# One block for all stages, and the experts' low parts on VectorE

## The diff under test

The 18 stages no longer open blocks; each returns its programs for TensorE, VectorE and ScalarE, and one block runs them one after the other on each engine. What a stage needed from the barrier it now waits for by name. SyncE and GpSimd run one loop over the whole stream. In `lru_in` each of eight pairs of sigmoids signals for itself, and `qkv` starts its first eight units on those signals. In the experts' stage (all but its first three tiles) VectorE makes the whole low part in one instruction of 2048 columns and GpSimd none; the copy of the hidden block to its high part moves from VectorE to ScalarE. The prologue keeps its own block.

```diff
@@ -164,47 +168,55 @@
                 body(n, n % RING, (n + ADA_TILES) // RING, n - t0)
 
 
-        lo_half = ctx.enter_context(nc.semaphore("lo_half"))
+        lo_dve = ctx.enter_context(nc.semaphore("lo_dve"))
         SHARED, SHARED_END = FIRST["experts"][0] + RING, FIRST["experts"][1]
-        HALF = TILE // 2
+        BY_DVE = SHARED_END - SHARED
 
         def ranges(t0, t1):
 
             cuts = [t0, min(max(SHARED, t0), t1), min(max(SHARED_END, t0), t1), t1]
-            return [(cuts[i], cuts[i + 1], i == 1) for i in range(3) if cuts[i] < cuts[i + 1]]
+            return [(cuts[i], cuts[i + 1], i) for i in range(3) if cuts[i] < cuts[i + 1]]
+
+        def pool_count(n):
+
+            return n + 1 - (BY_DVE if isinstance(n, int) and n >= SHARED_END else 0)
 
         def load_tiles(sp, t0, t1):
-            for a, b, shared in ranges(t0 - RING, t1 - RING):
-                def load(m, slot, turn, _, shared=shared):
-
-                    pool_count, dve_count = sp.to_reg(m + 1), sp.to_reg(m - (SHARED - 1)) if shared else None
-                    sp.wait_ge(lo_done, pool_count)
-                    if shared:
-                        sp.wait_ge(lo_half, dve_count)
+            for a, b, part in ranges(t0 - RING, t1 - RING):
+                def load(m, slot, turn, _, part=part):
+
+                    if part == 1:
+                        sp.wait_ge(lo_dve, sp.to_reg(m - (SHARED - 1)))
+                    else:
+                        sp.wait_ge(lo_done, sp.to_reg(m + 1 - (BY_DVE if part == 2 else 0)))
                     sp.dma_start(raw[:, slot, :], stream[m + (ADA_TILES + RING)]).then_inc(landed[slot], 16)
                 each_tile(sp, a, b, load)
 
         def split_lo(pool, t0, t1):
-            for a, b, shared in ranges(t0, t1):
-                def lo(n, slot, turn, _, first=HALF if shared else 0):
+            for a, b, which in ranges(t0, t1):
+                if which == 1:
+                    continue
+
+                def lo(n, slot, turn, _):
                     pool.wait_ge(hi_done, n + 1)
-                    for c in range(first, TILE, PIECE):
+                    for c in range(0, TILE, PIECE):
                         part = slice(c, c + PIECE)
                         last = nc.gpsimd.tensor_tensor(wlo[:, slot, part], raw[:, slot, part],
                                                        whi[:, slot, part].bitcast(F32), ALU.subtract)
                     last.then_inc(lo_done, 1)
                 each_tile(pool, a, b, lo)
 
-        def split_half(dve, m, slot):
+        def split_dve(dve, m, slot):
 
             dve.wait_ge(hi_done, m + 1)
-            nc.vector.tensor_tensor(wlo[:, slot, 0:HALF], raw[:, slot, 0:HALF], whi[:, slot, 0:HALF].bitcast(F32),
-                                    ALU.subtract).then_inc(lo_half, 1)
+            nc.vector.tensor_tensor(wlo[:, slot, :], raw[:, slot, :], whi[:, slot, :].bitcast(F32),
+                                    ALU.subtract).then_inc(lo_dve, 1)
 
         def tile_ready(pe, n, shared=False):
-            pe.wait_ge(lo_done, n + 1)
             if shared:
-                pe.wait_ge(lo_half, n - (SHARED - 1))
+                pe.wait_ge(lo_dve, n - (SHARED - 1))
+            else:
+                pe.wait_ge(lo_done, pool_count(n))
 
         def split_hi(act, n, slot, turn):
 
...
@@ -547,31 +558,6 @@
 
             def ready(self, pe):
                 return lambda k: pe.wait_ge(xm_r.sem, self.x + k + 1)
-
-        def stage(t0, t1, tensor, vector, scalar):
-
-
-            with nc.Block(no_gpsimd_drain=True) as block:
-                @block.sync
-                def _(sp):
-                    load_tiles(sp, min(t0 + 2 * RING, TILES) if t0 else RING, min(t1 + 2 * RING, TILES))
-
-                @block.gpsimd
-                def _(pool):
-                    split_lo(pool, min(t0 + RING, TILES) if t0 else 0, min(t1 + RING, TILES))
-
-                @block.scalar
-                def _(act):
-                    scalar(act)
-
-                @block.vector
-                def _(dve):
-                    vector(dve)
-
-                @block.tensor
-                def _(pe):
-                    tensor(pe)
-
 
         params_in, silu_c_done, ada_used, row_done = sig("params_in"), sig("silu_c_done"), sig("ada_used"), sig("row_done")
...
                 back_end(n_items - 1)
 
             def scalar(act):
+                act.wait_ge(ml_evac.sem, 8)
                 act.dma_start(tmp[0:GATE_ROWS, 1:3, :].rearrange("p a b -> p (a b)"),
                               const_d[0:GATE_ROWS, CONST_AT["select"]:CONST_AT["slots"]]).then_inc(select_in.sem, 16)
                 act.wait_ge(cols_ready.sem, 1)
@@ -1259,6 +1252,8 @@
 
             def vector(dve):
                 run = linked(dve, vlink)
+                dve.wait_ge(conv_act.sem, 4)
+                dve.wait_ge(tile_used, t0)
                 run(nc.vector.tensor_copy(mq[0], q_raw))
                 run(nc.vector.tensor_tensor(mq[1], q_raw, mq[0].bitcast(F32), ALU.subtract))
                 dve.wait_ge(cols_turned.sem, 1)
@@ -1348,7 +1343,7 @@
                 norm(n_items - 1)
                 gated(n_items - 1)
 
-            stage(t0, t1, tensor, vector, scalar)
+            return Stage(tensor, vector, scalar)
...
@@ -1393,6 +1389,7 @@
 
             def scalar(act):
                 run = linked(act, slink)
+                act.wait_ge(affine.sem, b_affine)
                 rms.act(act)
                 act.wait_ge(lam_sum.sem, 1)
                 nc.scalar.activation(small[:, 44:46], ps(0)[:, 0:2], ACT.Exp).then_inc(scal_b.sem, 1)
@@ -1415,8 +1412,8 @@
                 act.wait_ge(gelu_out.sem, 4)
                 for kb in range(KD):
                     nc.scalar.activation(r8[:, kb, :], ps(kb)[:, 0:256], ACT.Sigmoid, bias=v("b_rg", kb))
-                    last = nc.scalar.activation(i8[:, kb, :], ps(kb)[:, 256:512], ACT.Sigmoid, bias=v("b_ig", kb))
-                last.then_inc(gates_done.sem, 1)
+                    nc.scalar.activation(i8[:, kb, :], ps(kb)[:, 256:512], ACT.Sigmoid, bias=v("b_ig", kb))\
+                        .then_inc(gates_done.sem, 1)
 
             def vector(dve):
                 run = linked(dve, vlink)
@@ -1455,9 +1452,9 @@
                     dve.wait_ge(gelu_act.sem, j + 1)
                     nc.vector.scalar_tensor_tensor(out=work[:, j, :], in0=work[:, 9, :], scalar=1.0, in1=ps(4 + j),
                                                    op0=ALU.add, op1=ALU.mult).then_inc(gelu_out.sem, 1)
-                dve.wait_ge(gates_done.sem, 1)
-
-            stage(t0, t1, tensor, vector, scalar)
+                dve.wait_ge(gates_done.sem, KD)
+
+            return Stage(tensor, vector, scalar)
 
         qkv_evac, lru_tanh, lru_ratio, lru_sqrt, lru_prod = (sig(n) for n in ("qkv_evac", "lru_tanh", "lru_ratio", "lru_sqrt",
                                                                             "lru_prod"))
@@ -1471,6 +1468,8 @@
                     n = t0 + u
                     if u >= 8:
                         pe.wait_ge(qkv_evac.sem, u - 7)
+                    else:
+                        pe.wait_ge(gates_done.sem, u + 1)
                     outs = [ps(u % 8)[:, b * 256:b * 256 + 256] for b in range(2)]
                     if u < 8:
                         c_unit(pe, n, n % RING, outs, lat)
@@ -1479,6 +1478,7 @@
 
             def scalar(act):
 
+                act.wait_ge(gates_done.sem, KD)
                 for kb in range(KD):
...
                 down(EXPERTS - 2, 0)
                 down(EXPERTS - 1, 1)
 
-            def half_after(dve, n, slot):
+            def dve_after(dve, n, slot):
 
                 if not (isinstance(n, int) and n + RING >= t1):
-                    split_half(dve, n + RING, slot)
+                    split_dve(dve, n + RING, slot)
 
             def dense_pe(pe):
...
                 last.then_inc(scattered.sem, 1)
 
             def sparse_act(act):
+                def rounded(e, b, j):
+                    act.wait_ge(sp_t.sem, e * 4 + (j + 1))
+                    nc.scalar.copy(xh[0][:, j, b * P:b * P + P], ps(2)[:, 0:P]).then_inc(sp_h.sem, 1)
+
                 def after(n, base, e):
                     split_next(act, n, base % RING, turn(base, e) if not isinstance(e, int) else (n + ADA_TILES) // RING)
 
@@ -2122,10 +2135,14 @@
                             act.wait_ge(sp_f.sem, e * 4 + (j - 1))
                         nc.scalar.activation(work[:, 10, (j % 2) * P:(j % 2) * P + P], ps(j % 2)[:, 0:P], ACT.Silu)\
                             .then_inc(sp_gate.sem, 1)
+                        if j >= 1:
+                            rounded(e, b, j - 1)
                         after(n, t0 + j if first else t0 - 2 + j, e)
                     if not first:
-                        for j in range(2):
-                            after(down_tile(e - 1, j), t0 + 8 + j, e - 1)
+                        after(down_tile(e - 1, 0), t0 + 8, e - 1)
+                    rounded(e, b, 3)
```

(151 more changed lines are left out.)

## The computation

```python
def hier_moe(h, w_rt_group, b_rt_group, w_rt_expert, b_rt_expert, w_e_gate, w_e_up, w_e_down):
    """Top-1 expert group, then top-2 experts inside that group; gated-MLP experts."""
    B, S, D = h.shape                     # 1, 256, 1024
    t = h.reshape(B * S, D)
...
    def expert_step(acc, params):
        wg, wu, wd, c = params            # 1024x512, 1024x512, 512x1024, weight of each token
        hid = jax.nn.silu(t @ wg) * (t @ wu)
        return acc + c[:, None] * (hid @ wd).astype(jnp.float32), None
    y, _ = lax.scan(expert_step, acc0, (w_e_gate, w_e_up, w_e_down, combine.T))
```

## The kernel as it stood

| | |
|---|---|
| time, median of 3 runs | 3460.91 us (3459.53 to 3462.19) |
| profiled execution | 3466.36 us, span 3464.6 us, mean granted clock 0.929 |
| busy: TensorE (PE), its weight loads (PEld) | 2943.9 us (85%), 2457.2 us (71%) |
| busy: VectorE (DVE), ScalarE (ACT), GpSimd (POOL) | 1536.9 us (44%), 1210.3 us (35%), 2032.8 us (59%) |
| moved by DMA | 500.09 MB, mean 144 GB/s |
| a 1 MB load of `raw`, issue to landing | 4.8 us, median of 470 |

### Its profile

The page is one execution under the profiler, slowest core; times in us unless marked ns, Lnnn a source line. Parts: engine busy times, 40 slices in busy tenths (PEclk is TensorE's granted clock), DMA queues, the critical chain, the costliest instruction groups (busy, mean ns, idle before and its releaser), DMA issues. The chain is left out here.

```text
span 3464.6 us, 44433 instructions
## 1 busy us (share of the span) xinstructions
PE 2943.9 (85%) x16419; PEld 2457.2 (71%) x16419; DVE 1536.9 (44%) x2344; ACT 1210.3 (35%) x1234; POOL 2032.8 (59%) x1411
## 2 busy tenths in 40 slices
PE   9799988678899989999896799877785888888886
PEld 3578866566678768787694699767684777777775
DVE  1431327653431333222536533467666555555553
ACT  0221225442311232121434433353421555555552
POOL 0454536875344524444264478456371999999991
PEclk9899999888999999999997799888897999999997
DMA  8322223443122212222133235233240787878870
GB/s 320 110 97 85 97 85 122 157 165 112 63 95 86 97 72 85 85 98 85 61 131 112 103 146 182 98 110 134 85 143 33 289 292 285 296 274 297 292 275 18
DMA packets 70873, 500.09 MB, mean 144 GB/s; under 512 B 7908, under 2 KB 9988, under 8 KB 10436
## 3 DMA queue, kind: packets, MB, share of 16 engines
q1 hardware_dynamic: 67680, 492.86, 39.4%
q10 hardware_dynamic: 3048, 5.18, 0.4%
HBM read 496.71 MB, written 1.29 MB: 144 GB/s over the span
## 5 line engine op out<-in xcount | busy, mean ns | idle before, releaser
L193 POOL TENSOR_TENSOR wlo<-raw,whi 128x512 fp32r<-128x512 f32 x1406 | 2032.3, 1479 | 1399.3 <-ACT whi L213 1295.0
L213 ACT CAST whi<-raw 128x2048 fp32r<-128x2048 f32 x443 | 844.7, 1907 | 1685.1 <-PE bank L229 1420.5
L227 PE MATMUL bank<-xm,whi 128*128 128x512 f32 (+1 forms) x2432 | 849.2, 349 | 126.9 <-DVE xm L414 48.6
L228 PE MATMUL bank<-xm,whi 128*128 128x512 f32 (+1 forms) x2432 | 840.0, 345 | 0.0
L229 PE MATMUL bank<-xm,wlo 128*128 128x512 f32 (+1 forms) x2432 | 839.0, 345 | 0.0
L227 PEld LDWEIGHTS bank<-xm,whi 128*128 128x128 f32 x2432 | 478.7, 197 | 195.9 <-issue 75.5
L229 PEld LDWEIGHTS bank<-xm,wlo 128*128 128x128 f32 x2432 | 478.6, 197 | 50.7
L228 PEld LDWEIGHTS bank<-xm,whi 128*128 128x128 f32 x2432 | 479.5, 197 | 48.9
L201 DVE TENSOR_TENSOR wlo<-raw,whi 128x1024 fp32r<-128x1024 f32 x189 | 256.2, 1356 | 314.8 <-ACT whi L213 314.7
L227 PE MATMUL bank<-whi,hid 128*128 128x256 f32 x1024 | 303.3, 296 | 63.1 <-POOL wlo L193 55.0
L227 PE MATMUL bank<-hid,whi 128*128 128x512 f32 (+1 forms) x704 | 264.7, 376 | 45.4 <-DVE hid L736 45.4
(11 more groups left out here) (348 smaller groups left out, 3557.7 us busy)
## 6 DMA issues: line engine op xcount, KB each, us to landing
raw<-stream SPq DMA_DIRECT2D x470, 1024.0 KB, 4.8
h<-x_t ACTq DMA_DIRECT2D x1, 2048.0 KB, 10.0
out<-work ACTq DMA_DIRECT2D x1, 1024.0 KB, 4.8
late_rows<-tmp ACTq DMA_DIRECT2D x36, 4.0 KB
work<-constants ACTq DMA_DIRECT2D x1, 320.0 KB, 2.9
tmp<-constants ACTq DMA_DIRECT2D x1, 256.0 KB, 5.4
work<-constants ACTq DMA_DIRECT2D x1, 256.0 KB, 4.6
work<-p_t ACTq DMA_DIRECT2D x1, 256.0 KB, 2.6
```

What stands on the lines that cost most here:

```text
L193: last = nc.gpsimd.tensor_tensor(wlo[:, slot, part], raw[:, slot, part], whi[:, slot, part].bitcast(F32), ALU.subtract)
L213: nc.scalar.copy(whi[:, slot, :], raw[:, slot, :]).then_inc(hi_done, 1)
L227: pe.matmul(out, w_hi, x_hi, start=start, stop=False, skip_group_check=True)
L228: pe.matmul(out, w_hi, x_lo, start=False, stop=False, skip_group_check=True)
```

## Timing with the edit

Run time went down by 3.6%.

The changed kernel takes 3338.45 us (median of 4 runs, 3333.93 to 3347.97), the kernel before 3461.55 us beside it: a ratio of 0.9644, 95% interval 0.9616 to 0.9672, or 123 us less. The forecast was 3364 us, between 3325 and 3415.

The account below looks back on a forecast made before the run. GpSimd was taken to bound the experts' stage before, the ring of three raw buffers after. From 3461 us, 79 us off for the experts' tiles and 18 for the stage ends gave 3364 us, between 3325 and 3415.

Parts of the forecast that it names:

- GpSimd bounded the experts' stage before: Experts' stage, kernel before: GpSimd busy 97%, 3.62 us a tile as two 512-column pieces of 1.80 us, with TensorE close behind.
- The ring of three raw buffers sets the pace after, at 3.2 us a tile: Experts' stage after the change: three raw buffers allow three tiles in 9.6 us, 3.2 us a tile instead of 3.62.
- the forecast had 79: Experts' stage: 3.2 us instead of 3.62 over 189 tiles, minus 79 us.
- The forecast's round through one buffer: Experts' stage: 4.8 us issue to landing, 1.9 high part, about 2.5 low part, 0.4 hand-offs, 9.6 us.
- the forecast's 2.95 us for TensorE: Experts' stage: TensorE needs 2.95 us a tile with its transposes, less than the ring's 3.2.
- A whole low part takes VectorE 2.3 to 2.7 us: Experts' stage: VectorE's whole low part of a tile put at 2.3 to 2.7 us, its half taking 1.34 before.
- the forecast had 2.9: Experts' stage: VectorE needs about 2.9 us a tile, whole low part and small operations together.
- Stage ends, 18 us: Ends of the stages: each costs little, 0.59 us of VectorE's waiting at the first; 17 ends with some earlier starts, minus 18.
- The way to the other side: Experts' stage: VectorE's in-order whole-tile subtractions stall TensorE's transposes, 3.8 us a tile, kernel 3475 us; slower given 0.04.

## Looking back

### Why the prediction was right in direction and range, and wrong on the stage ends

The main cause of the 123 us is that VectorE now makes the low parts of the experts' weight tiles alone. Putting the old half and half split between VectorE and GpSimd back into the new kernel, and nothing else, raised it from 3338 to 3424 us: 86 us, of which the traces show 77 in the experts' stage. The one block for all stages is the rest, 40 us by timed runs (3465 us before, 3424 us with the one block and the old split) and 48 us when the same matmul is looked up in the traces before and after. It includes the copy moved to ScalarE; giving that back to VectorE changed nothing (3340 us).

- **GpSimd bounded the experts' stage before.** Right. Before, it was busy 97% there, with two pieces of 1.80 us for every tile of 3.63 us. With the loads cut in half and the split kept, the kernel fell only from 3424 to 3405 us, and GpSimd was busy 200 us of 200.
- **Why it was that slow** was not in the forecast, which took the 1.80 us as given. A piece takes 1.25 us at its shortest. With VectorE making 1536 columns and GpSimd only the last 512, the piece took 2.86 us, which is VectorE's 1.76 us and 1.10 more, and the kernel took 3373 us although GpSimd had a quarter of the work and idle time. The two engines' low parts run nearly one after the other. So half and half takes about 3.6 us (a piece of 2.3 beside VectorE's half and one of 1.3), one quarter on GpSimd 2.86, all on VectorE 2.29: at both sizes tried, the share that GpSimd had made the tile later than VectorE alone.
- **The ring of three raw buffers sets the pace after, at 3.2 us a tile.** Right: 3.19 us measured in the middle of the stage, 3.63 before, and the stage became 77 us shorter where the forecast had 79. The forecast's round through one buffer was 4.8 load, 1.9 high part, 2.5 low part and 0.4 hand-offs, 9.6 us; followed in the trace it is 4.94, 1.91, 2.29 and 0.38, 9.5 us. The load was put too short and the low part too long, and that these two nearly cancel is luck. With the quarter on GpSimd the low part with its wait is 2.9 us, the round 10.0 and a third of it 3.33, and 3.34 was measured. Fetching only half of each tile brought the kernel to 3297 us and a tile to 2.94, with TensorE busy 99%: the forecast's 2.95 us for TensorE was right too.
- **A whole low part takes VectorE 2.3 to 2.7 us.** The lower end, 2.29 us, since GpSimd no longer works beside it; with its small operations VectorE is busy 2.6 us a tile, where the forecast had 2.9. The Trainium skill, "GPSIMD Engine Reference", section 3.1, gives 2293 ns for a `tensor_tensor` addition of 2048 float32 columns on VectorE and 4497 ns on GpSimd. The first agrees with this trace's subtraction; no instruction of 2048 columns ran on GpSimd here, and four pieces of 1.25 us, the shortest, are 5.0 us.
- **Stage ends, 18 us.** This is the term that failed; it measured 40 to 48, of which 41 us can be read across the ends themselves. The forecast read one end, that of the first FFN, where the barrier held VectorE 0.59 us, and put the seventeen together at about 1 us each. Ends of that kind are cheap: that one gave 0.6 us, and nine of the seventeen gave 0.3 to 0.6 us each. At others, GpSimd reaches the barrier last. Its part of a stage ends with the low parts of the next stage's first three tiles, and after a stretch in which tiles are used up fast it is still making them, 12 pieces in 16.7 us, when everyone else is done. The starts of the attention core, the mLSTM core, the differential attention and the router came 8.2, 5.3, 6.5 and 6.5 us nearer to the work before them, 26.5 us in all, and in the trace of before GpSimd finished 6.0, 4.5, 5.0 and 5.0 us behind the last of the others there. With only that wait put back at every stage start, these four gains fell to 0.8 to 1.0 us each, and the kernel took 3372 us, 33 us more. The meeting of the other engines is the smaller rest; it was not tried alone, and neither were the early starts of qkv on its inputs' own signals, where 5.6 us were gained.
- **The way to the other side**, in which whole-tile subtractions on VectorE hold up the gating and the splitting of the hidden block, and a tile takes 3.8 us. TensorE's remaining waits were indeed for VectorE before its transposes, 36 us in 550 in the longest group, but they did not set the pace: with the copy of the hidden block given back to VectorE, busy 178 us of 200, the kernel took 3340 us, the same.

The kernel came out 26 us under the forecast's 3364, and the stage ends account for that.

### What to carry to other kernels

Before work is shared between VectorE and GpSimd, look at the shortest and the longest duration of the same instruction on each: if the longest is nearly the shortest plus the other engine's instruction (here 2.86 us against 1.25 and 1.76), the two take turns, and the faster engine alone can be quicker, as it was here. A barrier costs what its last arrival costs, and the last can be an engine whose work is meant for the next stage; read every stage end for the engine that arrives last, not one end for all. In a ring of buffers add up the load, each step until release and the hand-offs, divide by the number of buffers, and compare with each engine's own time for a tile: here 3.2 us against 2.94 us of TensorE.

### What the runs showed of the hardware

- A GpSimd subtraction of 512 float32 columns with both inputs in SBUF took 1.25 us at its shortest and 2.86 us when VectorE's subtraction of 1536 columns (1.76 us) ran at the same time. VectorE's 1024 columns, started while GpSimd was at work, took up to 2.37 us instead of 1.22.
- A 1 MB load took 4.8 us to land and one of 512 KB 3.6 us, with the ring of three in both; a 1 MB load with no other in flight took 4.8 us as well.
- TensorE at 99% busy in the experts' stage had a granted clock of 1.00 between 2700 and 3100 us of the kernel with half loads, and a tile then took 2.94 us.
